# Expert stage of a hybrid decoder trunk: the products with w2 wait piece by piece, and POOL splits the next w2 before it adds the block's rows to the residual

## The chip, the cores and the metric

The kernel runs on one NeuronCore of one Trainium2 chip. The metric is device time in microseconds (us) for one whole execution; the number given for a kernel is the median of its timed runs. Profile numbers come from one profiled execution, with its own time beside it.

## The reference

One decoder layer over 2048 tokens of width 1024: a token mixer with four branches, then a mixture of experts with a residual, then a last normalisation. All the work around the change is the mixture of experts:

```python
def expert_block(args):
    xb, e = args                                   # 128 rows of the normalised input, one expert
    h = jax.nn.silu(xb @ w1[e]) * (xb @ w3[e])     # 1024 -> 512
    return h @ w2[e]                               # 512 -> 1024
ys = lax.map(expert_block, (xs, block_e)).reshape(n_rows, d) * buf_w[:, None]
out = jnp.zeros((t_tok, d), jnp.float32).at[buf_tok].add(ys)
```

There are 32 experts in 4 groups; each token goes to two experts of one group. w1, w3 and w2 of an expert hold 2 MB each in float32.

## The kernel before

The program has stages behind barriers: the mixer, the merge of its branches, the routing (`route`), the experts (`run_experts`) and the last normalisation (`combine`). Only `run_experts` is changed. There every expert has exactly one full block of 128 slots, and ahead of it as many blocks of 64 slots ("half blocks") as its tokens need. Each engine runs its own loop over the 32 experts and, inside, over the half blocks, from a table of block numbers in SBUF; the engines keep step by counting semaphores alone. g below is the number of a block, e that of an expert.

**Full block.** Float32 precision comes from three products with rounded operands: a value is cut into a high part (fp32r, written by ACT as a copy) and a low part (the value less its high part). The block's rows lie gathered in `xg`; PE turns them (L1929, `turn_x`) and multiplies: 48 products with w1 and w3 (L1947, `expand`). ACT takes the tanh (L2038), DVE forms the gated rows `hg` (L2111, L2117), PE turns them (L1935, `turn_h`), ACT writes their high part (L2042), DVE their low part (L2122), and PE does 24 products with w2 into the banks `ybank[0]` and `ybank[1]` (L1958, `contract`). ACT copies both banks to `ysb` (L2092) and POOL adds the rows of `ysb` to the residual in DRAM with one indirect DMA that adds (L1891, `add_rows`), behind a small copy of the row numbers (L1886).

**Half block.** PE multiplies plain float32 values with the raw weights (L1972, L1983); ACT does L2046, L2047, L2051 and copies the result to `ysb` (L2068); POOL adds 64 rows (again L1891).

**Weights.** SP loads w1 and w3 of the next expert in four pieces (L1779) as DVE has split the present ones and the half blocks are through with them, and w2 (L1782) once POOL has split the present one. ACT writes high parts: L1787 for w1 and w3 (two pieces behind tanh, two behind the high parts of h), L1792 for w2, four pieces, at the end of the full block, behind the copies to `ysb`. Low parts: w1 and w3 by DVE (L1796), w2 by POOL (L1801, four pieces, `write_low2`), each piece behind its high part.

**Waits that matter.** `ysb` is one buffer. ACT's copies of block g wait in their own queue for `added` to say that the rows of block g-1 have landed in DRAM (`act.wait_ge(added, g * 16 + 16)`), in the full block and in the half block alike. POOL's `add_rows` of block g waits for the same, and for `y_set`, which ACT's copies raise. POOL's `gather` fetches the rows of block g+2 (L1771, L1774) once those of block g+1 have been turned.

Of the kernel before, what the change touches and what calls it, by code (L numbers as in the profile page):

```python
# [27 lines left out]
P = 128  # L28
# [10 lines left out]
FE = DE // P  # L39
# [1764 lines left out]
def run_experts(nc, dram, table, dest, scales, ends, wt):  # L1804
# [4 lines left out]
    with ExitStack() as ctx:  # L1809
        def sb(name, shape, dt=F32):  # L1810
            return ctx.enter_context(nc.sbuf_tensor(name, shape, dt))
# [5 lines left out]
        tbank, gate_ps, up_ps, tail_ps, ybank = ps[0:2], ps[2], ps[3:5], ps[5], ps[6:8]  # L1817
# [5 lines left out]
        h_hi, h_lo = sb("hT_hi", [P, FE, P], F32R), sb("hT_lo", [P, FE, P], F32R)  # L1823
# [8 lines left out]
        h_turned, h_high, h_split = sem("h_turned"), sem("h_high"), sem("h_split")  # L1832
        y_ps, y_free = sem("y_psum"), sem("y_read")
# [40 lines left out]
        @block.gpsimd  # L1874
        def _(pool):
            def gather(g):

                pool.wait_ge(turned, g * 2 + 2)
                pool.sem_inc(passed, 1)
                wt.gather(pool, dram, table[:, ds(g, 1)], g + 1)  # L1880

            def add_rows(g, n):

                pool.wait_ge(added, g * 16 + 16)
                pool.sem_inc(passed, 1)
                pool.tensor_copy(row_of[:], dest[:, ds(g, 1)]).then_inc(row_set, 1)  # L1886
                pool.wait_ge(y_set, g * 2 + 4)
                pool.sem_inc(passed, 1)
                pool.wait_ge(row_set, g + 1)
                pool.sem_inc(passed, 1)  # L1890
                pool.indirect_dma_start(dram["h"], bass.IndirectOffsetOnAxis(row_of[0:n], 0), ysb[0:n].rearrange("p c n -> p (c n)"), None,  # L1891
                                        compute_op=ALU.add).then_inc(added, 16)

            def half_block(g, e):
                gather(g + 2)
                add_rows(g, HB)

            def one(g, e, split):
                gather(g + 2)
                add_rows(g, P)  # L1900
                if split:
                    wt.write_low2(pool, pool.snap(e + 1))

            pool.memset(ident[:], 0.0).then_inc(idz, 1)
            pool.wait_ge(idz, 1)
            pool.dma_start(dram["h"][0:1, 0:P], ident[0:1, :]).then_inc(added, 16)
            pool.wait_ge(added, 16)
            pool.affine_select(out=ident[:], in_=ident[:], compare_op=ALU.not_equal, fill=1.0, base=0,
                               pattern=[[-1, P]], channel_multiplier=1).then_inc(idn, 1)
            wt.write_low13(pool, 0, 1)  # L1910
            wt.write_low13(pool, 0, 2)
            gather(1)
            wt.write_low13(pool, 0, 3)
            wt.write_low2(pool, 0)
            over_blocks(pool, half_block, one)

            total = pool.value_load(ends[0:1, E:E + 1], min_val=1, max_val=NB - 1)
            pool.wait_ge(gathered, total * 16 + 32)
            pool.sem_inc(passed, 1)
            pool.wait_ge(added, total * 16 + 16)  # L1920
            pool.sem_inc(passed, 1)

        @block.tensor
        def _(pe):
            def turn_x(g, h):
                if h == 0:
                    pe.wait_ge(gathered, g * 16 + 16)
                for k in range(4):
                    last = pe.transpose(tbank[h][:, k * P:(k + 1) * P], xg[:, (4 * h + k) * P:(4 * h + k + 1) * P], ident[:])  # L1929
                last.then_inc(turned, 1)  # L1930

            def turn_h(g, j):
                pe.wait_ge(gated, g * 2 + (j + 4))
                for c in range(2):
                    last = pe.transpose(hbank[j][:, c * P:(c + 1) * P], hg[:, j, c * P:(c + 1) * P], ident[:])  # L1935
                last.then_inc(h_turned, 1)

            def expand(g, e4):
                pe.wait_ge(x_split, g * 2 + 2)
                pe.sem_inc(h_ps, 1)  # L1940
                for w, bank in enumerate((gate_ps, up_ps[0])):
                    for k in range(KD):
                        if k % 4 == 0:
                            pe.wait_ge(wt.split13, e4 + (2 * w + k // 4 + 1))
                        cols = slice(k % 4 * DE, (k % 4 + 1) * DE)
                        for i, (x, weights) in enumerate(((x_hi, wt.hi13), (x_hi, wt.lo13), (x_lo, wt.hi13))):
                            last = pe.matmul(bank[:], x[:, k], weights[:, 2 * w + k // 4, cols],  # L1947
                                             start=(k + i == 0), stop=(k == KD - 1 and i == 2))
                    last.then_inc(h_ps, 1)

            def contract(g, f):
                if f % 2 == 0:
                    pe.wait_ge(h_split, g * 2 + (f // 2 + 2))
                for c in range(2):
                    if f == 0:
                        pe.wait_ge(y_free, g * 2 + (c + 2))
                    for i, (x, weights) in enumerate(((h_hi, wt.hi2), (h_hi, wt.lo2), (h_lo, wt.hi2))):
                        last = pe.matmul(ybank[c][:], x[:, f], weights[:, f, c * 512:(c + 1) * 512],  # L1958
                                         start=(f + i == 0), stop=(f == FE - 1 and i == 2))
                    if f == FE - 1:  # L1960
                        last.then_inc(y_ps, 1)

            def half_expand(g, e1):
                pe.wait_ge(x_plain, g * 2 + 2)
                pe.sem_inc(h_ps, 1)
                for j in range(2):
                    for k in range(KD):
                        cols = slice(k % 4 * DE + j * HC, k % 4 * DE + (j + 1) * HC)
                        for w in range(2):
                            if j == 0 and k % 4 == 0:  # L1970
                                pe.wait_ge(wt.in13[2 * w + k // 4], e1 * 16)
                            last = pe.matmul(half_ps[j][w * HB:(w + 1) * HB, 0:HC], xT[:, k], wt.raw13[:, 2 * w + k // 4, cols],  # L1972
                                             start=(k == 0), stop=(k == KD - 1))
                    last.then_inc(h_ps, 1)

            def half_contract(g, f, e1):
                if f == 0:
                    pe.wait_ge(y_free, g * 2 + 3)
                    pe.wait_ge(wt.in2, e1 * 16)
                if f % 2 == 0:  # L1980
                    pe.wait_ge(h_split, g * 2 + (f // 2 + 2))
                for c in range(2):
                    last = pe.matmul(ybank[0][c * HB:(c + 1) * HB, :], hT[:, f], wt.raw2[:, f, c * 512:(c + 1) * 512],  # L1983
                                     start=(f == 0), stop=(f == FE - 1))
                    if f == FE - 1:
                        last.then_inc(y_ps, 1)

            def half_block(g, e1):
                half_expand(g, e1)
                turn_h(g, 0)  # L1990
                turn_x(g + 1, 0)
                turn_x(g + 1, 1)
                for f in range(FE):
                    if f == 1:
                        turn_h(g, 1)
                    half_contract(g, f, e1)

            def one(g, e4):
                expand(g, e4)
                turn_x(g + 1, 0)  # L2000
                turn_x(g + 1, 1)
                turn_h(g, 0)
                turn_h(g, 1)
                pe.wait_ge(wt.split2, e4 + 4)
                for f in range(FE):
                    contract(g, f)

            pe.sem_inc(turned, 2)

            pe.sem_inc(h_ps, 2)  # L2010
            pe.sem_inc(h_turned, 1)
            pe.sem_inc(y_ps, 1)
            pe.wait_ge(idn, 1)
            turn_x(0, 0)
            turn_x(0, 1)
            with pe.Fori(0, E) as e:
                b0 = pe.value_load(ends[0:1, ds(e, 1)], min_val=0, max_val=NB - 1)
                b1 = pe.value_load(ends[0:1, ds(e + 1, 1)], min_val=1, max_val=NB - 1)
                e4, e1 = pe.snap(e * 4), pe.snap(e + 1)
                final = pe.snap(b1 - 1)  # L2020
                with pe.If(b0 < final):
                    with pe.Fori(b0, final) as g:
                        half_block(g, e1)
                one(final, e4)
# [252 lines left out]
```

## Time and profile before

| | us |
|---|---|
| median of 3 runs (2731.97 to 2739.22) | 2733.46 |
| the profiled execution, its whole time | 2733.41 |
| its span, from the first to the last instruction | 2731.6 |
| expert stage in it, about | 1814 to 2683 |
| PE busy in the span | 2436.6 (89%) |
| POOL busy in the span | 664.9 (24%) |
| mean granted clock of PE | 0.943 of full |

How to read it: busy time is a sum over stages with different limits, so the rows further down are from the expert stage alone. A bracket behind a row is the idle time of the engine ahead of that instruction and what ended it; "issue" stands for a wait that the profile can't put down to anything. A merged row (x4) begins with its first instruction and its second number is the time over all of them. An indirect DMA's row on POOL is the time in which POOL issues it; when it has landed is told by the DMA view.

### The profile page before, as it was taken

Reading aid. Unit: us, or ns where it says so; the run is one execution under the profiler, and the core shown is the slowest. Engines: PE = TensorE matmul, PEld = TensorE weight load, DVE = VectorE, ACT = ScalarE, POOL = GpSimd, SP = SyncE. Lnnn points to the kernel's source line nnn. Section 1 sums busy time; section 2 is a strip of 40 time slices with the busy share of each in tenths; the row PEclk is TensorE's granted clock in tenths of the full one; section 3 lists DMA queues with packets and bytes.
Section 4 is the critical chain, followed back from the end, with each engine's and each line's share of the span. In section 5 each row is a group of like instructions: output and inputs, shape, how many; then the busy total and the mean of one; then the engine's idle time right before and its main releaser. Section 6 shows DMA issues by size and latency. Waiting matters only on the chain. (4 is left out here: it accounts for less than half of the span.)

```text
span 2731.6 us, 35111 instructions
## 1 busy us (share of the span) xinstructions
PE 2436.6 (89%) x11116; PEld 1834.7 (67%) x11117; DVE 1333.6 (49%) x1973; ACT 1047.4 (38%) x1271; POOL 664.9 (24%) x515
## 2 busy tenths in 40 slices
PE   6779589789999999999999999579999999999990
PEld 5567467568866887588857886366666666677670
DVE  6767465544342343333333333546455556456554
ACT  4423224122221222122212222236556666567653
POOL 3911001000000000000000000065645656556660
PEclk9889889899998999999999999679999999999995
DMA  8753637353352335233343335358877977789887
GB/s 239 280 200 116 220 141 230 118 153 97 98 178 85 96 96 175 105 87 96 96 179 92 96 96 190 125 170 303 275 263 260 310 260 250 263 299 343 280 267 269
DMA packets 360698, 511.91 MB, mean 187 GB/s; under 512 B 31884, under 2 KB 215440, under 8 KB 360656
## 3 DMA queue, kind: packets, MB, share of 16 engines
q1 hardware_dynamic: 344192, 454.50, 48.6%
q0 software_dynamic: 16464, 56.90, 8.3%
q8 instruction: 21, 0.34, 0.1%
q14 instruction: 21, 0.17, 0.0%
HBM read 426.66 MB, written 84.68 MB: 187 GB/s over the span
## 5 line engine op out<-in xcount | busy, mean ns | idle before, releaser
L1420 PE MATMUL mrgps<-xn_hi,w_hi 128*128 128x512 f32 x1024 | 403.4, 394 | 9.0 <-DVE w_lo L1489 9.0
L1420 PE MATMUL mrgps<-xn_lo,w_hi 128*128 128x512 f32 x1024 | 402.4, 393 | 0.0
L1420 PE MATMUL mrgps<-xn_hi,w_lo 128*128 128x512 f32 x1024 | 402.0, 393 | 0.0
L1801 POOL TENSOR_TENSOR w_lo<-w_raw,w_hi 128x1024 fp32r<-128x1024 f32 x128 | 326.0, 2736 | 0.9 <-ACT w_hi L1792 0.9
L1603 POOL IOTA io_g<- 128x4 f32 x1 | 0.1, 144 | 1184.4 <-POOLq L1218 1184.4
L1796 DVE TENSOR_TENSOR w_lo<-w_raw,w_hi 128x2048 fp32r<-128x2048 f32 x125 | 280.6, 2305 | 0.1
L1371 ACT ACTIVATE gt<-mrgps,mb 128x512 f32<-128x512 f32 x128 | 88.2, 689 | 447.7 <-PE mrgps L1420 447.7
L1489 DVE TENSOR_TENSOR w_lo<-w_raw,w_hi 128x1280 fp32r<-128x1280 f32 x129 | 192.5, 1492 | 124.0 <-ACT w_hi L1354 122.2
L686 PE MATMUL mixps<-xn_hi,win_hi 128*128 128x512 f32 x448 | 188.1, 420 | 68.3 <-DVE xn_lo L864 23.0
L1787 ACT ACTIVATE w_hi<-w_raw 128x2048 fp32r<-128x2048 f32 x128 | 240.1, 1915 | 14.1 <-DMA w_raw<-in_expert_w_dram 13.9
L1354 ACT ACTIVATE w_hi<-w_raw 128x1280 fp32r<-128x1280 f32 x129 | 164.5, 1275 | 195.1 <-DVE tmp L1510 135.2
L1420 PEld LDWEIGHTS mrgps<-xn_hi,w_hi 128*128 128x128 f32 x1024 | 195.0, 190 | 50.9 <-issue 10.3
L1440 PE MATMUL mrgps<-wout,merged 128*128 128x512 f32 x512 | 222.1, 593 | 6.7 <-DVE merged L1512 6.7
L1420 PEld LDWEIGHTS mrgps<-xn_hi,w_lo 128*128 128x128 f32 x1024 | 194.7, 190 | 41.0
L1420 PEld LDWEIGHTS mrgps<-xn_lo,w_hi 128*128 128x128 f32 x1024 | 194.8, 190 | 40.6
L1510 DVE SCALAR_TENSOR_TENSOR tmp<-gt,mrgps 128x512 f32<-128x512 f32 x96 | 66.0, 688 | 301.1 <-PE mrgps L1420 301.1
L1947 PE MATMUL exps<-w_hi,xT_hi 128*128 128x512 f32 x512 | 205.4, 401 | 2.8 <-DVE xT_lo L2129 2.0
L1947 PE MATMUL exps<-w_lo,xT_hi 128*128 128x512 f32 x512 | 203.4, 397 | 0.0
L1947 PE MATMUL exps<-w_hi,xT_lo 128*128 128x512 f32 x512 | 203.2, 397 | 0.0
L686 PE MATMUL mixps<-xn_lo,win_hi 128*128 128x512 f32 x448 | 181.1, 404 | 0.0
L686 PE MATMUL mixps<-xn_hi,win_lo 128*128 128x512 f32 x448 | 180.8, 403 | 0.0
L1440 PEld LDWEIGHTS mrgps<-wout,merged 128*128 128x128 f32 x512 | 96.3, 190 | 125.1 <-issue 116.7
(403 smaller groups left out, 4048.6 us busy)
## 6 DMA issues: line engine op xcount, KB each, us to landing
w_raw<-in_expert_w_dram SPq DMA_DIRECT2D x128, 1024.0 KB, 10.0
w_raw<-in_merge_gate_w_dram SPq DMA_DIRECT2D x132, 512.0 KB, 4.1
w_raw<-in_expert_w_dram SPq DMA_DIRECT2D x32, 2048.0 KB, 14.1
win_hi<-w_in_parts SPq DMA_DIRECT2D x42, 512.0 KB, 3.9
win_lo<-w_in_parts SPq DMA_DIRECT2D x42, 512.0 KB, 5.4
w_raw<-in_branch_w_dram SPq DMA_DIRECT2D x132, 128.0 KB, 4.0
w_raw<-in_x_dram SPq DMA_DIRECT2D x16, 512.0 KB, 10.6
xr<-in_x_dram SPq DMA_DIRECT2D x16, 512.0 KB, 4.6
```

The lines of the kernel that those rows point to most:

```text
L686: last = pe.matmul(ring.bank(key)[:], w[:, n % NW, cols], x[:, k], start=(k + j == 0), stop=(k == KD - 1 and j == 2))
L1354: act.activation(w_hi[:, k % 2].rearrange("p k n -> p (k n)"), w_raw[:, k].rearrange("p k n -> p (k n)"), ACT.Copy).then_inc(w_hi_set, 1)
L1371: act.activation(gt[:], gbank[k % 2][:], ACT.Tanh, scale=0.5, bias=mb[:, k, ds(d, 1)]).then_inc(g_free, 1)
L1420: last = pe.matmul(bank[:], w[:, k % 2, kk], x, start=(kk == w_tiles[0] and j == 0), stop=(kk == w_tiles[-1] and j == 2))
L1440: last = pe.matmul(bbank[h][:], merged[:, kk, t * P:(t + 1) * P], wout[:, kk, h * 512:(h + 1) * 512], start=(kk == 0), stop=(kk == KD - 1))
L1489: dve.tensor_tensor(lo, w_raw[:, k].rearrange("p k n -> p (k n)"), hi.bitcast(F32), ALU.subtract).then_inc(w_split, 1)
L1510: dve.scalar_tensor_tensor(tmp[:], gt[:], 1.0, bbank[k % 2][:], ALU.add, ALU.mult).then_inc(b_free, 1)
L1603: pool.iota(io_g[:], [[1, G]], base=0, channel_multiplier=0, **kw).then_inc(consts, 1)
L1787: act.activation(self.hi13[:, i], self.raw13[:, i], ACT.Copy).then_inc(self.high13, 1)
L1796: eng.tensor_tensor(self.lo13[:, i], self.raw13[:, i], self.hi13[:, i].bitcast(F32), ALU.subtract).then_inc(self.split13, 1)
L1801: eng.tensor_tensor(self.lo2[:, f], self.raw2[:, f], self.hi2[:, f].bitcast(F32), ALU.subtract).then_inc(self.split2, 1)
L1947: last = pe.matmul(bank[:], x[:, k], weights[:, 2 * w + k // 4, cols], start=(k + i == 0), stop=(k == KD - 1 and i == 2))
```

## The change

In `contract`, PE no longer waits for all four low pieces of w2 ahead of the first product. Each piece f is waited for just ahead of its own products. And the products are put in another order: for two values of f the eight with the high part of h, which wait for the high part alone (`h_high`), then the four with the low part of h behind `h_split`. The number of products is the same, 24. On POOL, `write_low2` for the next expert now stands ahead of `add_rows` of the full block.

```diff
             def one(g, e, split):
                 gather(g + 2)
-                add_rows(g, P)
                 if split:
                     wt.write_low2(pool, pool.snap(e + 1))
+                add_rows(g, P)
...
-            def contract(g, f):
-                if f % 2 == 0:
-                    pe.wait_ge(h_split, g * 2 + (f // 2 + 2))
-                for c in range(2):
-                    if f == 0:
-                        pe.wait_ge(y_free, g * 2 + (c + 2))
-                    for i, (x, weights) in enumerate(((h_hi, wt.hi2), (h_hi, wt.lo2), (h_lo, wt.hi2))):
-                        last = pe.matmul(ybank[c][:], x[:, f], weights[:, f, c * 512:(c + 1) * 512],
-                                         start=(f + i == 0), stop=(f == FE - 1 and i == 2))
-                    if f == FE - 1:
-                        last.then_inc(y_ps, 1)
+            def contract(g, e4):
+                for j in range(2):
+                    two = (2 * j, 2 * j + 1)
+                    pe.wait_ge(h_high, g * 2 + (j + 2))
+                    for f in two:
+                        pe.wait_ge(wt.split2, e4 + (f + 1))
+                        for c in range(2):
+                            if f == 0:
+                                pe.wait_ge(y_free, g * 2 + (c + 2))
+                            for i, weights in enumerate((wt.hi2, wt.lo2)):
+                                pe.matmul(ybank[c][:], h_hi[:, f], weights[:, f, c * 512:(c + 1) * 512], start=(f + i == 0), stop=False)
+                    pe.wait_ge(h_split, g * 2 + (j + 2))
+                    for c in range(2):
+                        for f in two:
+                            last = pe.matmul(ybank[c][:], h_lo[:, f], wt.hi2[:, f, c * 512:(c + 1) * 512], start=False, stop=(f == FE - 1))
+                        if j == 1:
+                            last.then_inc(y_ps, 1)
...
-                pe.wait_ge(wt.split2, e4 + 4)
-                for f in range(FE):
-                    contract(g, f)
+                contract(g, e4)
```

On POOL, in the full block of an expert that has another behind it (`row_of` holds row numbers, `w_lo` and `w_hi` are parts of w2; L1801 stands four times on either side):

```order
 L1774 DMA xg<-xn,idx 128x1024
-L1884 ISA
...
-L1886 COPY row_of<-slot_rows 128x1
-L1887 ISA
-L1891 DMA residual<-ysb,row_of 2176x1024
-L1800 REGISTER_ALU
-L1801 TENSOR_TENSOR w_lo<-w_raw,w_hi 128x1024
...
+L1801 TENSOR_TENSOR w_lo<-w_raw,w_hi 128x1024
+L1884 ISA
...
+L1886 COPY row_of<-slot_rows 128x1
+L1887 ISA
+L1891 DMA residual<-ysb,row_of 2176x1024
```

The adding DMA and its row numbers have moved behind the four pieces; the gather ahead of them keeps its place. Nothing moves in POOL's half block.

On PE, at the end of the full block (`exps` are the PSUM banks, `hT_hi` and `hT_lo` the parts of h):

```order
-L1958 MATMUL exps<-w_hi,hT_hi 128x512
-L1958 MATMUL exps<-w_lo,hT_hi 128x512
-L1958 MATMUL exps<-w_hi,hT_lo 128x512
-L1956 REGISTER_ALU
...
+L1961 MATMUL exps<-w_hi,hT_hi 128x512
+L1961 MATMUL exps<-w_lo,hT_hi 128x512
+L1959 REGISTER_ALU
...
+L1965 MATMUL exps<-w_hi,hT_lo 128x512 x4
```

Products with `hT_lo` stood at every third place; now four of them close each half of the 24, and the first comes behind eight others.

## Rows read from the trace of the kernel before

**Rows 1.** The page: the span, and busy time of PE.
```profile
span 2731.6 us, 35111 instructions
PE 2436.6 (89%) x11116; PEld 1834.7 (67%) x11117; DVE 1333.6 (49%) x1973; ACT 1047.4 (38%) x1271; POOL 664.9 (24%) x515
```
**Rows 2.** Groups by line, 1785 to 2690 us: busy, mean ns | idle before.
```profile
L1958 PE MATMUL exps<-w_hi,hT_hi 128*128 128x512 f32 x256 | 108.1, 422 | 39.3 <-POOL w_lo L1801 26.6 <-issue 12.6
...
L2092 ACT ACTIVATE ysb<-exps 128x512 f32<-128x512 f32 x64 | 38.3, 598 | 75.5 <-PE exps L1958 69.2 <-ACT ysb L2092 6.3
...
L2068 ACT ACTIVATE ysb<-exps 64x512 f32<-64x512 f32 x34 | 20.2, 594 | 45.3 <-PE exps L1983 44.9
```
**Rows 3.** Who waited for whom, 1785 to 2690 us; then SP's own, from 1815.
```profile
PE exps L1958 <- POOL w_lo L1801: 26.6, 14, 4.6
...
SPq L1866 <- ACTq L2057: 156.2, 17, 12.3
```
**Rows 4.** Timeline of ACT: first and last full block's copy to ysb.
```profile
1831.10 0.60 ACT L2092 ACTIVATE ysb<-exps 128x512 f32<-128x512 f32 x1 [7.71 <-PE exps L1958]
...
2671.62 0.60 ACT L2092 ACTIVATE ysb<-exps 128x512 f32<-128x512 f32 x1 [6.70 <-PE exps L1958]
```
**Rows 5.** Timeline of POOL, a full block and the half block behind it.
```profile
1961.33 2.51 POOL L1891 DMA_INDIRECT residual<-ysb,row_of  x1 [6.43 <-ACT ysb L2092]
1963.28 10.48 POOL L1801 TENSOR_TENSOR w_lo<-w_raw,w_hi 128x1024 fp32r<-128x1024 f32 x4
...
1975.73 0.19 POOL L1886 COPY row_of<-slot_rows 128x1 int32 x1
1976.78 1.47 POOL L1891 DMA_INDIRECT residual<-ysb,row_of  x1 [0.86 <-POOL row_of L1886]
```
**Rows 6.** Timeline of ACT over the same pair, up to the next full block.
```profile
1958.99 0.60 ACT L2092 ACTIVATE ysb<-exps 128x512 f32<-128x512 f32 x1 [1.52 <-PE exps L1958]
1959.79 0.60 ACT L2092 ACTIVATE ysb<-exps 128x512 f32<-128x512 f32 x1 [0.20 <-ACT ysb L2092]
1960.50 3.90 ACT L1792 ACTIVATE w_hi<-w_raw 128x1024 fp32r<-128x1024 f32 x4
...
1972.23 1.21 ACT L2068 ACTIVATE ysb<-exps 64x512 f32<-64x512 f32 x2 [2.64 <-PE exps L1983]
1977.83 0.60 ACT L2038 ACTIVATE th<-exps 128x512 f32<-128x512 f32 x1 [4.39 <-PE exps L1947]
1978.33 3.71 ACT L1787 ACTIVATE w_hi<-w_raw 128x2048 fp32r<-128x2048 f32 x2
1983.87 0.60 ACT L2034 ACTIVATE xT_hi<-exps 128x512 fp32r<-128x512 f32 x1 [1.84 <-PE exps L1929]
1984.54 0.38 ACT L2042 ACTIVATE hT_hi<-exps 128x256 fp32r<-128x256 f32 x1
...
1990.81 0.60 ACT L2092 ACTIVATE ysb<-exps 128x512 f32<-128x512 f32 x1 [1.52 <-PE exps L1958]
```
**Rows 7.** Timeline of PE: first product with w2 of the next full block.
```profile
1985.48 0.47 PE L1958 MATMUL exps<-w_hi,hT_hi 128*128 128x512 f32 x1 [0.58 <-issue]
```
**Rows 8.** DMA issues, windows from 2674, 1961, 1833 and 2578 us, median landing.
```profile
residual<-ysb,row_of POOLq DMA_INDIRECT x1, 6.1
...
residual<-ysb,row_of POOLq DMA_INDIRECT x1, 7.4
...
residual<-ysb,row_of POOLq DMA_INDIRECT x1, 10.1
...
residual<-ysb,row_of POOLq DMA_INDIRECT x1, 11.8
```
**Rows 9.** Windows: length, PE, PEld, DVE, ACT, POOL busy, clock, DMA share, GB/s.
```profile
1971.60:1976.60 5.00, 5.00 (x22) 3.81 (x21) 0.00 (x0) 1.19 (x2) 3.48 (x4) 1.00 1.00 373
...
2655.00:2662.00 7.00, 7.00 (x32) 5.63 (x31) 0.99 (x2) 2.66 (x4) 7.00 (x4) 1.00 0.50 76
```
**Rows 10.** Timeline of POOL: four pieces of w2 between two full blocks.
```profile
2602.20 9.92 POOL L1801 TENSOR_TENSOR w_lo<-w_raw,w_hi 128x1024 fp32r<-128x1024 f32 x4
```
**Rows 11.** Timeline of PE: a wait for POOL; then the window behind it.
```profile
1898.85 0.50 PE L1958 MATMUL exps<-w_hi,hT_hi 128*128 128x512 f32 x1 [1.72 <-POOL w_lo L1801]
...
1899.90:1903.30 3.40, 3.40 (x10) 2.64 (x8) 3.40 (x2) 2.05 (x2) 3.39 (x2) 0.50 0.91 309
```

## The prediction, on record before the changed kernel ran

> **What bounds the kernel now.** I read the page first: a span of 2731.6 us with PE busy for 89% of it [rows 1]. Then the groups of the expert stage. The first product with w2 of a full block is the only place where PE stands idle for long: 39.3 us in all, 26.6 of them put down to POOL's low pieces of w2, in 14 waits of at most 4.6 us, and 12.6 to "issue" [rows 2, 3]. Where PE waits for nothing else, the idle time there is 0.58 us per block [rows 7], which is the high part of h being finished first and its low part behind it. So PE bounds the stage nearly everywhere, and POOL bounds it at 14 places.
>
> Which 14? ACT copies 32 full blocks (64 copies, two each) and 17 half blocks (34 copies) to `ysb` [rows 2], and SP waits for a half block at 17 experts [rows 3], so no expert has two. 17 of the 31 steps from one full block to the next go over a half block, 14 go directly. The 14 waits are those: where a half block lies between, POOL has over 11 us more (31.82 against some 20). From the first to the last full block's copy ("y" below) the stage takes 2671.62 - 1831.10 = 840.5 us [rows 4]. I recompute that stretch as 17 pairs (full, half, full) and 14 direct steps. A pair takes 1990.81 - 1958.99 = 31.82 us where nothing is late [rows 6].
>
> **What the change takes away.** With the pieces waited for singly and the high parts first, PE starts when `h_high` is there. That is 0.5 us earlier per block (of the 0.58), 32 x 0.5 = 16 us at most. In the direct steps the wait for POOL goes: after the last piece 8 of 24 products are left, not all of them. POOL also starts its pieces earlier: today the first begins at 1963.28, 2.9 us behind the end of the copies at 1959.79 + 0.60 = 1960.39 [rows 5, 6]. The first high piece ends one quarter of 3.9 us and a little (1.05) after 1960.50, so POOL could begin at 1961.6, 1.7 us sooner. All this together is worth the 39.3 us of idle time, and about 7 more that follow from it: 46 us, if nothing becomes late.
>
> **What becomes late.** The addition to the residual is issued now 0.94 us behind the copies, 1961.33 against 1960.39, and in the changed order only behind the four pieces. Its landing is not an end in itself, but ACT's next copy to `ysb` waits for it, in ACT's queue, and behind that copy stand in the same queue the next tanh, two high pieces of w1, and the high parts of x and h. Counted from y, the start of a full block's copies:
> - copies end at +1.40, first high piece of w2 at +2.56 (1960.50 + 1.05 - 1958.99), POOL starts at +2.6 [rows 6];
> - four pieces 10.48 us in a pair [rows 5], 9.92 in a direct step, where DVE is further along with its own pieces [rows 10]: +13.1 and +12.5;
> - copy of the row numbers and the wait for it, 1976.78 - 1975.73 = 1.05 us [rows 5]: the DMA is issued at +14.15 and +13.55;
> - it lands L later, and ACT's next copy can start 0.05 behind it.
>
> A half block's copy starts today at 1972.23 - 1958.99 = +13.24 [rows 6]. That is before the DMA would even be issued. A direct step is PE-bound at some 18.7 us (the step from the half block's copy to the full block's is 31.82 - 13.24 = 18.6, and the change of the two ends nearly cancels), and 13.6 + L is more than that unless L is under 5.1. So the new wait is certain wherever L is above 5.
>
> **L.** Issue to landing of 128 rows is 6.1 us for the very last block, with no load running, 7.4 in a light moment, 10.1 and 11.8 beside the weights [rows 8]. In a pair the new time of issue (the equivalent of 1973.1) lies in the stretch in which the DMA engines are full, share 1.00 [rows 9]. I take L = 10 there. In a direct step the share is about 0.50 with only w2 under way [rows 9], later 1.00; I take 8.5. Bounds of both: 6.1 and 11.8.
>
> By a rule of the Trainium skill (DMA: Bandwidth & Descriptors, "Anatomy of one DMA — SWDGE (gpsimd) path") a DMA that POOL issues takes about 2.0 us and its bytes over 436 GB/s, an estimate of 3.2 us for these 512 KB. By it L would be under 5 and the change would win its 46 us. The trace does not agree: the shortest of its additions needs 6.1 [rows 8]. It is a rival below, from rows.
>
> **What hangs on ACT in a pair.** Let s be the start of the half block's copies. They take 1.21; tanh can start at s + 1.3 and the high pieces of w1 0.5 later, for 3.71: s + 5.5 [rows 6]. Then the high part of x, 0.67 until the high part of h can follow, 0.38 for that: s + 6.55. PE's products with w2 start there, s + 6.6. Today they start at 1985.48, 13.25 behind the half block's copy; without the new wait they would come at 12.7. PE itself would be ready at about y + 26, ACT at y + 14.2 + 10 + 6.6 = y + 30.8: the stall reaches PE. From the first product to the next y are 1990.81 - 1985.48 = 5.33 us, and 0.23 more because the first bank now closes two products before the end and not three: s + 12.15.
>
> **The sum.** Pair: 14.2 + L + 12.15 = 26.35 + 10 = 36.35, against 31.82. Direct step: 13.6 + 8.5 = 22.1. 17 x 36.35 + 14 x 22.1 = 618 + 309.4 = 927.4, less 840.5: +86.9. The first full block is outside this stretch; its wait of up to 4.6 us [rows 3] shrinks, for pieces singly: -3.5. What hides a cost: PE's slower start in a direct step costs nothing, since the copy waits for the landing anyway. The gather of the next rows, now behind the addition in POOL's queue, is some 1 to 3 us later and is hidden by ACT's lateness; without that cover it would cost as much.
>
> **PE's clock.** Behind a wait of 1.72 us PE ran at 0.50 of its clock (1.2 GHz) for 3.4 us [rows 11], which costs it half of that, about 1.6 us. Of the 14 waits a minority shows it. In a pair PE will now stand for two gaps of 2 to 4 us, and the slow stretch would fall on products that are on the path: between 0 and 17 x 1.6 = 27 us. I take half, 13.5. Sum: 86.9 - 3.5 + 13.5 = +97. The profiled execution took 2733.4, the same as the median, so the forecast is 2830 us.
>
> **Rivals.**
> - *The landing is early enough (faster).* For L under 5 no copy waits: 840.5 - 17 x 0.5 - 14 x 0.5 - the 31 us of waits; with the first block -50, 2683 us. For it: today the landing is never waited for, and a quiet system lands in 6.1. Against: 6.1 is already too long, and a half block's copy comes before the issue. 4%.
> - *All landings are quick.* Break-even is 14 x (13.6 + L) + 17 x (26.35 + L) = 844, L = 6.6. With L = 6.1 to 7.1 the result is within -16 to +15, say 2738; at 7.4 it is +24, 2757. For it: the slower cycle leaves the DMA engines more idle time, and DVE is idle at the time of issue. Against: share 1.00 at that place [rows 9]. 12%, a third of it no measurable change and a sixth faster.
> - *ACT's stall does not reach PE in pairs.* Then a pair is 31.3 and the sum 17 x 31.3 + 309.4 - 844 = -2.5, no change: 2731 us. Against: tanh and the high part of h stand behind the waiting copy in ACT's own queue. 4%.
> - *Everything at its upper end.* L = 11.8 in both and all slow clocks: 17 x 38.15 + 14 x 25.4 - 844 + 27 = +187, 2920 us. For it: two of the four rows that I picked are over 10 [rows 8]. 10%.
>
> **How the numbers follow.** The forecast case (L from 8 to 11, some slow clocks) gets 70%. 2755 to 2890 holds it and most of the quick and of the high landings. A measurement of this kernel tells some 0.3%, 8 us, from no change: slower 0.86, same 0.08, faster 0.06.
>
> **What would show it.** Right: on ACT the copies L2092 and L2068 of the old numbering wait for a DMA (the adding one) instead of PE, at nearly every block, by 5 to 10 us in half blocks; PE's idle time ahead of the products with w2 is put down to ACT and grows from 39 to over 80 us; POOL issues the addition 12.5 us behind the copies and waits no more for them. Wrong: L under 6.6, or half blocks whose copy starts 13 us behind y, or PE idle for less than 39 us at that place.

## The result, and the profile after

The changed kernel takes 2855.2 us (median of 4 runs, 2853.2 to 2863.8) against 2734.0 for the one before (4 runs): a ratio of 1.045, 95% interval 1.044 to 1.046, or 121 us more. The forecast was 2830, in a range of 2755 to 2890. The profiled execution took 2855.2 us, its span is 2853.4.

The page of the changed kernel shows PE busy for 35 us more (2436.6 before, [rows 1]) with the same number of products; the mean granted clock of the whole run is 0.926 and was 0.943. The rest of the 121 us is waiting:

```profile
span 2853.4 us, 35143 instructions
PE 2471.8 (87%) x11116; PEld 1852.9 (65%) x11117; DVE 1354.7 (47%) x1973; ACT 1042.8 (37%) x1271; POOL 674.0 (24%) x515
```

Who waited for whom in its expert stage (us in total, times, longest); lines up to L1896 are numbered as before, ACT's copies are now L2096 (full block) and L2072 (half block):

```profile
POOL w_lo L1801 <- ACT w_hi L1792: 232.8, 31, 10.8
ACT ysb L2072 <- DMA residual<-ysb,row_of: 197.8, 17, 14.1
ACT ysb L2096 <- DMA residual<-ysb,row_of: 127.0, 14, 10.6
POOL row_of L1886 <- DMA residual<-ysb,row_of: 95.9, 18, 6.7
...
PE exps L1935 <- DVE hg L2142: 47.6, 12, 7.2
...
PE exps L1961 <- ACT hT_hi L2046: 30.7, 18, 2.2
...
PE exps L1929 <- DMA xg<-xn,idx: 26.3, 10, 2.9
```

Before, both copies waited for PE [rows 2]. Now all 17 copies of half blocks and 14 of 32 of full blocks wait for the adding DMA, the 14 being those right behind another full block. PE's wait for POOL's pieces, 26.6 us before [rows 3], is nearly gone, and others have come. The groups by line show where PE stands idle now:

```profile
L1961 PE MATMUL exps<-w_hi,hT_hi 128*128 128x512 f32 x256 | 117.9, 461 | 32.5 <-ACT hT_hi L2046 30.7 <-POOL w_lo L1801 0.7
...
L1935 PE MATMUL exps<-x_ident,hg 128*128 128x128 f32 x196 | 46.3, 340 | 67.0 <-DVE hg L2142 47.6 <-DVE hg L2121 19.3
```

Ahead of the products with w2 (L1961) it is 32.5 us, less than the 39.3 of before [rows 2]. The larger wait is for DVE's gated rows, ahead of the turn of h (L1935); 47.6 us of it lie in half blocks, ahead of a copy that waits for the landing anyway.

One pair in the changed kernel, the counterpart of [rows 5] and [rows 6]. POOL first:

```profile
2382.20 12.19 POOL L1801 TENSOR_TENSOR w_lo<-w_raw,w_hi 128x1024 fp32r<-128x1024 f32 x4 [6.71 <-ACT w_hi L1792]
2394.32 0.19 POOL L1886 COPY row_of<-slot_rows 128x1 int32 x1
2395.36 1.61 POOL L1891 DMA_INDIRECT residual<-ysb,row_of  x1 [0.85 <-POOL row_of L1886]
...
2398.22 1.00 POOL L1774 DMA_INDIRECT xg<-xn,idx  x1 [0.84 <-POOL idx L1771]
```

And ACT, from one full block's copies over the half block's to the next full block's:

```profile
2379.54 0.60 ACT L2096 ACTIVATE ysb<-exps 128x512 f32<-128x512 f32 x1 [1.27 <-PE exps L1965]
...
2405.02 1.21 ACT L2072 ACTIVATE ysb<-exps 64x512 f32<-64x512 f32 x2 [13.49 <-DMA residual<-ysb,row_of]
2406.55 0.60 ACT L2042 ACTIVATE th<-exps 128x512 f32<-128x512 f32 x1 [0.31 <-ACT ysb L2072]
2407.04 3.70 ACT L1787 ACTIVATE w_hi<-w_raw 128x2048 fp32r<-128x2048 f32 x2
2410.64 0.59 ACT L2038 ACTIVATE xT_hi<-exps 128x512 fp32r<-128x512 f32 x1
2411.12 0.38 ACT L2046 ACTIVATE hT_hi<-exps 128x256 fp32r<-128x256 f32 x1
...
2417.14 0.60 ACT L2096 ACTIVATE ysb<-exps 128x512 f32<-128x512 f32 x1 [1.27 <-PE exps L1965]
```

The DMA is issued at y + 15.8, lands at y + 25.5, and the half block's copy starts there. Behind it everything in ACT's queue runs almost without a break until the high part of h, and PE's products start at 2411.55. From the half block's copy to the next y are 12.12 us; the forecast had 12.15.

The windows from the first to the last y, of the kernel before and of the changed one (length, busy PE, PEld, DVE, ACT, POOL, granted clock, DMA share, GB/s):

```profile
1831.10:2671.62 840.52, 797.74 (x4170) 577.75 (x4169) 458.00 (x536) 519.78 (x632) 499.25 (x316) 0.99 0.84 280
```
```profile
1823.61:2793.86 970.25, 840.69 (x4170) 601.76 (x4168) 483.69 (x539) 515.01 (x631) 511.95 (x318) 0.93 0.73 244
```

970.25 - 840.52 = 129.7 us more in this stretch, and the first y comes 7.5 us sooner. Of the 129.7, 43 are longer busy time of PE for the same 4170 instructions at the lower clock, and 87 are idle time; part of the 43 is hidden where PE waits for ACT anyway. I split the stretch by the copies' starts: 14 direct steps and 17 pairs, each pair as full-to-half and half-to-full.

| mean, us | direct step | full to half | half to full | pair |
|---|---|---|---|---|
| before | 20.86 | 13.69 | 18.58 | 32.27 |
| changed | 25.11 | 23.30 | 13.09 | 36.39 |
| forecast, without clock | 22.1 | 24.2 | 12.15 | 36.35 |

The direct steps give 14 x 4.25 = 59.5 us, the pairs 17 x 4.12 = 70.

### The profile page after: what moved, and what is told of

Same layout as the page of the kernel before. It is cut to its first block and busy times, and to the rows that moved or that the text cites. A ratio compares the mean times of both kernels' runs of the same rounds, so it can differ in the third digit from the quotient of the medians.

```text
span 2853.4 us, 35143 instructions
## 1 busy us (share of the span) xinstructions
PE 2471.8 (87%) x11116; PEld 1852.9 (65%) x11117; DVE 1354.7 (47%) x1973; ACT 1042.8 (37%) x1271; POOL 674.0 (24%) x515
## 5 line engine op out<-in xcount | busy, mean ns | idle before, releaser
L1801 POOL TENSOR_TENSOR w_lo<-w_raw,w_hi 128x1024 fp32r<-128x1024 f32 x128 | 337.5, 2666 | 232.8 <-ACT w_hi L1792 232.8
L1796 DVE TENSOR_TENSOR w_lo<-w_raw,w_hi 128x2048 fp32r<-128x2048 f32 x125 | 301.9, 2478 | 0.1
```

The source lines that it names most:

```text
L1796: eng.tensor_tensor(self.lo13[:, i], self.raw13[:, i], self.hi13[:, i].bitcast(F32), ALU.subtract).then_inc(self.split13, 1)
L1801: eng.tensor_tensor(self.lo2[:, f], self.raw2[:, f], self.hi2[:, f].bitcast(F32), ALU.subtract).then_inc(self.split2, 1)
```

## The experiments

Theory: the loss is the ring "copies - four pieces - adding DMA - landing - next copies". The rivals in turn: the new order of the products; the DMA moved at all; POOL's pieces beside DVE's; the gather that now stands behind the addition. Before each run is quoted what was on record.

**One half of the change at a time.** POOL's old order with the new products:

```diff
                 gather(g + 2)
+                add_rows(g, P)
                 if split:
                     wt.write_low2(pool, pool.snap(e + 1))
-                add_rows(g, P)
```

> The changed kernel with POOL's old order: the rows are added ahead of the four low pieces of w2, and only the products with w2 are in the new order with single waits. Theory (the loss comes from the adding DMA that is issued late, which ACT's next copy to ysb waits for): all of the loss goes, and what is left is the gain of the products: 0.5 us per full block (16 us) and most of the 26.6 us that PE waited for POOL, less some 10 us where the load of w2 holds the direct steps: 2695 us, 38 less than before. ACT's copies wait for no DMA. Rival (the new order of products itself is slow, or gaps in PE's work cost clock): 2733 or more, up to 2855.

Measured: 2729.2 us against 2732.2, ratio 0.9989 (0.9979 to 0.9999). The loss is gone, but so is the gain.

And the kernel before with the opposite edit, POOL's order alone:

> The kernel before with only POOL's order changed: the products with w2 wait for all four pieces, as before. Theory: the whole loss is here, and the piecewise products made it smaller by little, since ACT is what they wait for; products start 0.5 us later per block than in the changed kernel, on the path only in the 17 pairs (8 us): 2863 us. The copies in half blocks wait for the adding DMA by 10 us and more. Rival (the two parts only do harm together): at most 2760.

Measured: 2855.1 us, ratio 1.045 (1.043 to 1.047), the same as both parts together. The copies wait for the DMA by 203.7 and 118.3 us. So POOL's order carries all of the loss, and the piecewise products took nothing off it; the 8 us that I expected of them in pairs did not show.

**Taking the landing out of ACT's way.** The changed kernel with two buffers:

```diff
-        ysb = sb("ysb", [P, 2, 512])
+        ysb = sb("ysb", [P, 2, 1024])
...
+                side = act.snap(g % 2)
-                    act.activation(ysb[:, n], ybank[n][:], ACT.Copy, scale=0.5).then_inc(y_set, 1)
+                    act.activation(ysb[:, ds(side, 1), n * 512:(n + 1) * 512], ybank[n][:], ACT.Copy, scale=0.5).then_inc(y_set, 1)
```

One more small DMA raises `added` by 16 at the start, POOL's own waits for it are higher by 16, and ACT's are left as they are, so that they mean the block before the last.

> The changed kernel with two buffers for ysb, taken in turn, so that ACT's copy of block g waits for the rows of block g-2 and not of g-1; POOL picks the buffer by a branch, and one more small DMA stands ahead of the loop. POOL's order stays that of the changed kernel, so the adding DMA is issued just as late and lands just as late. Theory (it is the wait for the landing in ACT's queue alone): PE bounds the stage again, 2690 us. Rival (POOL's pieces now lie beside DVE's and both get slower, or the DMA queues collide): 2800 us or more, since both stay as they are.

Measured: 2800.0 us, ratio 1.025 (1.023 to 1.027). Direct steps fell to 20.34, but the pairs stayed at 36.64 (15.79 and 20.85), with no copy waiting for a landing. The theory's 2690 is out by 110 us; the rival's bound, 2800 or more, is just met. So the wait is worth 55 us, and something else holds the pairs at nearly the same mean length. Behind that mean are two kinds of pairs. The ten that don't stand right behind a direct step fall from 38.28 to 36.70; the seven right behind one rise from 33.70 to 36.55, and in them ACT now waits 2.1 to 4.1 us for the load of w2 and waited for none before.

Half of that edit, a buffer of its own for half blocks, with its copy waiting for one block less:

```diff
+        ysb_half = sb("ysb_half", [HB, 2, 512])
...
-                    act.activation(ysb[0:HB, n], ybank[0][n * HB:(n + 1) * HB], ACT.Copy, scale=0.5).then_inc(y_set, 1)
+                    act.activation(ysb_half[:, n], ybank[0][n * HB:(n + 1) * HB], ACT.Copy, scale=0.5).then_inc(y_set, 1)
```

> The changed kernel with a buffer of its own for the half blocks' copies, which wait for the rows up to block g-2 only; full blocks still wait for those of g-1. Theory: the 17 pairs fall from 36.4 to about 31.5 us (83 us less), and the 14 direct steps stay at 24 to 25 us: 2772 us, a little more of it gained back if the landing is quicker. Rival (the loss in pairs is clock and the gather that comes late, not ACT's wait): within 20 us of the changed kernel, 2835 to 2855.

Measured: 2841.4 us, ratio 1.039 (1.038 to 1.041). Direct steps 25.24 as expected (24 to 25), pairs 35.4 and not 31.5. The rival's 2835 to 2855 came out: taking ACT's wait out of the half blocks gives back 14 us, not 83.

PE's trace in the kernel with two buffers names what holds the pairs, once in each part:

```profile
1973.43 0.44 PE L1939 MATMUL exps<-x_ident,hg 128*128 128x128 f32 x2 [1.66 <-DVE hg L2148]
```
```profile
1993.03 1.09 PE L1933 MATMUL exps<-x_ident,xg 128*128 128x128 f32 x8 [2.79 <-DMA xg<-xn,idx]
```

The second is the gather: it is issued at 1983.45, y + 18.9, behind the adding DMA; before it was at 1974.72, y + 15.7. It also lands 9.5 us after its issue, where it took 7.5. The two issues, before and with two buffers:

```profile
1974.72 1.00 POOL L1774 DMA_INDIRECT xg<-xn,idx  x1 [0.84 <-POOL idx L1771]
```
```profile
1983.45 0.99 POOL L1774 DMA_INDIRECT xg<-xn,idx  x1 [0.85 <-POOL idx L1771]
```

The first is DVE, which comes late to the half block.

**The place of the DMA, by dose.** The addition stands behind one, two or three of the four pieces and ahead of the rest (shown for one):

```diff
                 if split:
-                    wt.write_low2(pool, pool.snap(e + 1))
+                    nxt = pool.snap(e + 1)
+                    wt.write_low2(pool, nxt, range(1))
                 add_rows(g, P)
+                if split:
+                    wt.write_low2(pool, nxt, range(1, FE))
```

> The changed kernel with the adding DMA behind one of the four low pieces of w2, the other three behind it. Theory (loss by the landing that ACT waits for): the DMA is issued about 6.5 to 7 us behind y and lands at 17; half blocks' copies, due at 13 to 14.6, wait 2 to 3 us, which does not reach PE, and direct steps of 18.65 are not held. Left against the kernel with the products alone changed (2729 us): POOL's first piece now lies beside DVE's, which makes DVE late in half blocks, 1.5 us per pair: 2750 us. Rival (every moved DMA costs, wherever it is put): over 2790. Rival (DVE beside POOL costs nothing): 2729.

> The same with two pieces ahead of the adding DMA. Theory: issued at 9.6 us behind y, landed at 19.6; a half block's copy then waits 5 to 6 us and ACT is ready for the products at y + 26.2, about when PE is; direct steps come to 19.6 to 20, which the load of weights holds at 21 already: 2755 us. Rival (ACT's lateness counts in full from the first microsecond): 17 x 5.5 more, 2820 or above.

> The same with three pieces ahead. Theory: issued at 12.5, landed at 22.4; a pair is 22.4 + 12.15 = 34.6 us and some slow clock, a direct step 22.5 to 23: 2805 us, half way to the changed kernel. Rival (a step and not a slope, as when the gather behind the DMA decides): as the changed kernel, 2845 to 2855, or as k2.

| pieces ahead of the DMA | us | ratio | issued at y + | direct step | pair |
|---|---|---|---|---|---|
| 0 (products only) | 2729.2 | 0.999 | 2.5 | 21.09 | 32.06 |
| 1 | 2763.2 | 1.011 | 9.0 | 20.95 | 34.26 |
| 2 | 2767.2 | 1.013 | 11.3 | 21.06 | 34.46 |
| 3 | 2786.1 | 1.020 | 13.6 | 21.15 | 35.47 |
| 4 (the change) | 2855.2 | 1.045 | 14.0 | 25.11 | 36.39 |

(Issue times are means over all full blocks.) Direct steps do not move until the landing passes the 21 us that they take anyway, as the ring says; then they jump. That part of the theory holds. Its times missed both ways: one and two pieces cost 34 and 38 us against the products alone where I had 21 and 26, and there the ring decides little; three pieces cost 57 where I had 76.

The jump between three and four pieces is not one of the issue. In direct steps the DMA is issued at y + 14.4 and y + 14.7, but with three pieces it lands 6.1 to 6.5 us later and with four 10.4 on average. What the last piece also decides is the load of the next w2, which SP may start once POOL has split the present one. With three pieces ahead the addition goes first and the load 4.3 us behind it; with four the load goes first, by 0.7 us in nearly all of them:

```profile
2515.74 1.61 POOL L1891 DMA_INDIRECT residual<-ysb,row_of  x1 [0.85 <-POOL row_of L1886]
...
2520.08 0.37 SPq L1782 DMA_DIRECT2D w_raw<-in_expert_w_dram  x1
```
```profile
2593.63 0.37 SPq L1782 DMA_DIRECT2D w_raw<-in_expert_w_dram  x1
```

The first two rows are of the kernel with three pieces (that addition landed after 6.1 us), the last of the changed one, where the addition at 2594.33 took 12.2. In the changed kernel's last direct step, in which nothing is left to load, an addition issued at the same y + 13.0 landed after 6.3 us. That the load going first is what lengthens the landing is my reading of these rows. DVE's pieces also lie beside the issue in many of the long ones, and I built no kernel that parts the two.

**The other two mechanisms apart.** Two buffers, and the DMA behind one piece:

> The kernel with two ysb buffers, with the adding DMA behind one piece instead of all four. With two buffers no copy waited for a landing, and still the pairs took 36.6 us there: copy to copy 15.8 and 20.85 instead of 13.0 and 18.4. Theory: a second cost of the late DMA, the gather of the next rows, which stands behind it in POOL's queue, was issued and landed late, and PE waited for it (30.5 us); with the addition 9 us earlier the second part of the pair is 18.4 again, the first stays at 14.6 because POOL and DVE still work beside each other: 2750 us, the same as with one buffer and one piece. Rival (the branch by which POOL picks the buffer and the second buffer themselves cost): it stays near 2800 or over 2770 at least.

Measured: 2773.2 us, ratio 1.015 (1.013 to 1.017): not the 2750 of the theory, and within the rival's 2770 or more. Half-to-full is 18.67 again and full-to-half stays at 15.85. But the theory's reason, a gather issued earlier, is not what happened. In the ten pairs that don't stand right behind a direct step the gather is issued at y + 18.7, as with the DMA behind four pieces; it lands after 7.3 us and not 9.5. It still stands behind the four pieces, which now end at y + 17.7 and ended at y + 15.0 with the addition first (products alone). A second buffer brings nothing here; it is 10 us slower than one buffer with the DMA at this place, and I have no cause for that beyond the longer code around the copies.

In this kernel DVE's four low pieces beside POOL's first:

```profile
1993.52 11.07 DVE L1796 TENSOR_TENSOR w_lo<-w_raw,w_hi 128x2048 fp32r<-128x2048 f32 x4
```
```profile
1999.49 2.95 POOL L1801 TENSOR_TENSOR w_lo<-w_raw,w_hi 128x1024 fp32r<-128x1024 f32 x1 [6.90 <-ACT w_hi L1792]
```

Before, the same four take 8.89 us (1987.49 on). Over the stage DVE's pieces take 2305 ns each before, 2298 with the products alone, 2478 in the changed kernel and 2747 here. The Trainium skill (SBUF — State Buffer, "Who interferes with whom") says that DVE and POOL share a pair of SBUF ports under an exclusive lock, and that a DVE instruction with two inputs in SBUF contends with a POOL instruction that reads SBUF. The trace agrees: the four are longer by 2.2 us, which is about one whole piece of the other engine (2.36 us by itself, below).

To see whether that is what PE waits for, one more wait: POOL starts when DVE is through.

```diff
+                    pool.wait_ge(wt.split13, nxt * 4 + 4)
                     wt.write_low2(pool, nxt, range(1))
```

> The kernel with two ysb buffers and the adding DMA behind one piece, with one more wait: POOL starts its low pieces of w2 only when DVE is through with its four of w1 and w3. Theory (the 2.5 us per pair that are left come from POOL and DVE at work on their pieces side by side, DVE's taking 2747 ns each instead of 2300): DVE's are 2300 again, the first part of a pair (copy to copy) falls from 15.85 to 13.0, pairs to about 31.7: 2735 us, 38 less than without the wait. Rival (the late start costs POOL more than it saves, or DVE's slowness isn't what PE waits for): no gain, 2773 or more.

Measured: 2789.1 us, ratio 1.020 (1.018 to 1.022), slower instead of faster. POOL's first piece by itself:

```profile
2006.78 2.36 POOL L1801 TENSOR_TENSOR w_lo<-w_raw,w_hi 128x1024 fp32r<-128x1024 f32 x1 [9.98 <-DVE w_lo L1796]
```

In the ten pairs that don't stand right behind a direct step, the first part did what the theory said and the second undid it (copy to copy; the gather's issue and landing counted from y, and PE's wait for it, are means):

| us | full to half | half to full | gather issued | landed | PE's wait |
|---|---|---|---|---|---|
| products only, addition first | 13.0 | 18.3 to 18.8 | 16.0 | 24.1 | 0.1 |
| two buffers, DMA behind one piece, DVE and POOL together | 14.64 | 18.7 to 19.2 | 18.7 | 26.0 | 0.4 |
| the same, POOL behind DVE | 13.17 | 20.9 to 21.2, once 22.4 | 19.1 | 26.6 | 2.5 |
| two buffers, DMA behind four | 14.64, in three 13.17 | 21.1 to 24.4 | 18.7 | 28.1 | 3.0 |

DVE beside POOL makes PE 1.5 us late, and that cause was put in and taken out. The gather is late in all of the last three rows, and in them PE turns the next rows as soon as it has landed. The two costs don't add up, they lie over one another: with DVE's 1.5 us in, PE waits 0.4 us for the gather, with them out 2.5. So taking the first away gave nothing back. No kernel here has the pieces moved and the gather ahead of them, so what the gather alone is worth is read from its waits and was not tested. PE's wait for it in the kernel of the third row:

```profile
2027.67 0.55 PE L1937 MATMUL exps<-x_ident,xg 128*128 128x128 f32 x3 [2.55 <-DMA xg<-xn,idx]
```

**Where the products' gain went.** The kernel with the products alone waits for loads of weights in its direct steps. ACT there:

```profile
2522.87 3.91 ACT L1792 ACTIVATE w_hi<-w_raw 128x1024 fp32r<-128x1024 f32 x4 [2.78 <-DMA w_raw<-in_expert_w_dram]
...
2533.22 1.91 ACT L1787 ACTIVATE w_hi<-w_raw 128x2048 fp32r<-128x2048 f32 x1 [3.53 <-DMA w_raw<-in_expert_w_dram]
```

and the window over three direct steps in a row, with a DMA share of 0.98:

```profile
2475.75:2543.76 68.01, 58.77 (x250) 46.52 (x248) 40.29 (x41) 43.92 (x46) 44.02 (x25) 0.90 0.98 345
```

Two kernels with a lighter load settle it; they leave out three quarters of each w2 but the first, so their results are wrong and only their times are used:

```diff
-        eng.dma_start(self.raw2[:], self.io["expert_w2"][0, ds(e, 1)].rearrange("o (k p) n -> p (o k) n", p=P)).then_inc(self.in2, 16)
+        src = self.io["expert_w2"][0, ds(e, 1)].rearrange("o (k p) n -> p (o k) n", p=P)
+        n = FE if whole else 1
+        eng.dma_start(self.raw2[:, 0:n], src[:, 0:n]).then_inc(self.in2, 16)
```

> The kernel with the products alone changed (POOL's old order), loading of w2 only the first quarter for every expert but the first (512 KB instead of 2 MB; the other three quarters stay those of expert 0, so the products use wrong weights). Theory: that kernel gained 3 us and not 38 because in direct steps (21.09 us, DMA share about 1.0) the weights' load is the bound; with 4.7 MB per expert instead of 6.3 the direct steps fall to 18.7 to 19: 2697 us, 32 less. Rival (something else holds the direct steps): 2725 or more.

> The kernel before with the same lighter load of w2, as the one to compare with. Theory: its direct steps of 20.86 us are held by POOL's wait (20.3) first and by the load only in part: they fall to 20.2, and the kernel by some 9 us: 2724 us. So the changed products are worth 25 us or more where the load is light. Rival (the products gain nothing by themselves): both light kernels are equal.

Measured: 2695.7 us with the new products (ratio to the kernel before 0.987, 0.985 to 0.988) and 2721.7 with the old ones (0.996, 0.994 to 0.997). Direct steps are 19.29 and 20.49 us, pairs 31.36 and 31.82. So the new products are worth 26 us where the load leaves room, and 3 where it does not.

## Why the prediction was right, and where it was not

*The new wait.* Right in place and kind: the copies of all half blocks, and of the full blocks behind a full one, wait for the adding DMA. The chain behind the half block's copy was forecast at 12.15 us, and the undisturbed ones measure 12.12 to 12.14. In half blocks the copies wait 11.6 us on average, where the prediction's sign was 5 to 10. One sign came out the other way. PE's idle time ahead of the products with w2 was to grow from 39 to over 80 us, and less than 39 was named as a sign of being wrong; it is 32.5. The stall does reach PE, which stands idle 87 us more in the stretch, but mostly elsewhere: ahead of the turn of h, 67.0 us (7.8 before), and of the turn of x, 29.7 (3.4 before).

*The size in pairs.* 36.35 and 0.8 for the clock (13.5 over 17) against 36.39 on average. That it is so near is luck. There are two kinds: ten pairs take 38.28 us, with DVE and POOL together making the four pieces up to 12.2 us long and not 10.48, and the seven right behind a direct step take 33.70, with pieces of 9.3 and landings of 7.7 to 8.6. Over all 17 the landing is 9.1 and not 10, which makes room for the slow clock.

*The size in direct steps.* This is the term that was mis-sized, 22.1 against 25.11. Two parts of it were too small. L was taken as 8.5, on the argument that only w2 is under way when the DMA is issued; its mean is 10.4, and two steps in a row show 12.2 and 12.1: 14 x 1.9 = 27 us. And the DMA is issued at y + 14.7 on average, not 13.6, as the pieces take up to 12.4 us beside DVE's in these steps too: 14 x 1.1 = 15 us. Two rows had been misread. The 0.50 of [rows 9] is from the last direct step (y at 2650.92), in which no weights are left to load; w2 had been issued at 2645.79 and had landed by 2653.3 at the latest, and the window from 2655 to 2662 holds nothing but the addition's own packets, but for 0.4%:

```profile
2645.79 0.37 SPq L1782 DMA_DIRECT2D w_raw<-in_expert_w_dram  x1
```
```profile
q0 software_dynamic: 144, 0.52, 49.4%
```

The same stretch of another direct step, 2579.5 to 2586.5, has a share of 1.00. And the 9.92 us of [rows 10] are from a pair, not from a step between two full blocks: a half block's copy starts at 2612.04. In the changed kernel POOL's issue of the addition takes up to 3.6 us there and not 1.5:

```profile
2594.33 3.62 POOL L1891 DMA_INDIRECT residual<-ysb,row_of  x1 [0.86 <-POOL row_of L1886]
```
```profile
2606.57 0.60 ACT L2096 ACTIVATE ysb<-exps 128x512 f32<-128x512 f32 x1 [10.58 <-DMA residual<-ysb,row_of]
```

Together 42 us too little. The value of [rows 8] for a loaded moment, 10.1, would have been the better choice: both loaded rows there are from direct steps, and the light one, 7.4, is from a pair. The estimate of 3.2 us by the formula of the Trainium skill (DMA: Bandwidth & Descriptors, "Anatomy of one DMA — SWDGE (gpsimd) path") is contradicted by every run whose trace has the landings: the shortest of 128 rows was 6.0 us.

*The clock.* Half-to-full is 13.09 on average where it is 12.12 undisturbed, 17 x 0.97 = 16 us. The trace parts them. In seven pairs the 24 products with w2 take 7.06 to 7.65 us at a mean granted clock of 0.70 to 0.77 (part at 1.2 GHz, part at 2.4), in the other ten 5.59 at 1.00; one of each, with the columns of the windows above:

```profile
2411.55:2417.14 5.59, 5.58 (x24) 4.43 (x24) 5.59 (x8) 4.32 (x4) 0.00 (x0) 1.00 0.30 94
2449.53:2457.18 7.65, 7.65 (x24) 5.97 (x24) 7.65 (x9) 4.30 (x5) 0.00 (x0) 0.70 0.25 69
```

That is 12 us; 13.5 were forecast. The other 4.6 us are in five pairs whose products begin 0.6 to 1.2 us later. Ahead of each slow stretch PE had stood idle for 2.4 to 2.9 us, waiting for the gather; it had so in three pairs more, whose products ran at full clock. I have not separated the clock by a run of its own.

*The gain taken off.* Wrong. "46 us, if nothing becomes late" was worked out from PE's waits, with no look at what else held those 14 steps. DMA share was about 1.0 there, which the window rows of the kernel before could have told ([rows 9] has 1.00 in a pair; its direct steps from 2118.06 to 2159.19 show 0.97). The rival with an early landing was priced at 2683; in the nearest run, the products alone, no copy waits for a landing, and it takes 2729. The 46 us are in the rivals' prices and not in the sum of the forecast, so the forecast did not suffer by it.

*The gather.* The prediction had it "hidden by ACT's lateness; without that cover it would cost as much", 1 to 3 us. It proved more than a remark: with the cover off, PE waits 2.5 to 3.9 us for it in ten of the pairs, and this holds them at 36.70 us. DVE beside POOL, which I had not priced as a cost to PE, lies under it. Taking away the wait that the forecast is about gives back 55 us of 121, net all of it in direct steps. So the ring decides the time in the changed kernel, but it is not the only thing between it and the old one. Whether the gather was free under its cover is open too, since the slow stretches of the clock followed PE's waits for it.

Of the 34 us between the kernel with the products alone and the one with the DMA behind one piece, the ten pairs hold 15 (33.05 against 31.56 us): there DVE beside POOL makes PE late by 1.5 us, and the gather lands just as late. The seven pairs right behind a direct step hold 22 (35.98 against 32.78). In them ACT waits 2.4 to 4.5 us for the load of w2, with the products alone 0 to 3.0; SP issues that load at y + 17.4 to 19.4 of the direct step ahead, and at 15.4 to 18.0 with the products alone. This is read from the traces, and no run takes it out. Direct steps give 2 back.

## What to carry to other kernels

When a step is moved behind others on an engine's queue, ask who waits for its *completion*, not who waits for its engine: a buffer that is free again only when a DMA has landed turns the move into a ring, and its length is a sum of rows that the profile already has. Its length is not fixed by the issue alone: the moved work also releases loads, and whether they go ahead of the DMA or behind it went along with landings of 10.4 or 6.2 us here. Read the moved step's neighbours too: here the gather behind it landed 1 us before it was wanted (y + 23.4 against 24.2), and came to be issued 3 us later. Two late steps on different engines can hide each other, and taking one away then gives nothing. And a wait of the busiest engine is a gain only up to the next bound in the same stretch; a DMA share near 1.0 there says that the next bound is at hand.

## What the runs showed of the hardware

DVE's low pieces and POOL's, both from SBUF to SBUF with two inputs, lengthen one another: 11.07 us for four of DVE's against 8.89, with one POOL piece beside them at 2.95 where the same on its own takes 2.36. An adding indirect DMA of 128 rows of 4 KB landed 6.0 to 13.3 us after its issue over all traces that have the landing, 6.1 to 6.5 in the direct steps of the kernel with three pieces ahead of it and 8.8 to 12.2 in those of the changed kernel, but for the last one's 6.3. The DMA share alone does not tell them apart: it was up to 1.05 over the short ones and 0.94 to 1.01 over the long ones. POOL's issue of such a DMA takes 1.5 to 1.6 us, and up to 3.6 with DVE's low pieces beside it: in the traces of the kernel before, the changed one and the products alone, all 64 issues of over 2 us lie beside one of those pieces, and 4 of the 78 of under 1.7 us do. One of 64 rows took 7.0 to 8.0 us in the kernel before, beside loads, and 4.5 to 5.9 in the changed kernel, where it comes later in the pair.
